# Weights stored in blocks in the order of SBUF, with shifted sections and work moved between engines

**Profiler page.** One profiled execution on the slowest core, in us unless ns is written; L12 is line 12 of the kernel. 1 busy time (PEld: TensorE's weight loads), 2 busy tenths in 40 slices (PEclk: granted clock), 3 DMA queues, 4 the chain that ended last, 5 costly groups with the idle time before them and its releaser, 6 DMA issues.

```text
span 873.5 us, 14981 instructions; the slowest of 8 cores (865.9 to 873.5 us)
## 1 busy us (share of the span) xinstructions
PE 813.2 (93%) x4791; PEld 404.4 (46%) x4791; DVE 415.8 (48%) x799; ACT 367.3 (42%) x731; POOL 215.1 (25%) x242
## 2 busy tenths in 40 slices
PE   1398889899999999999998999999999999999996
PEld 0244434744455544544444444444444444444474
DVE  1135938889578578753311354223343233433143
ACT  4257646756577647443222143431333412341131
POOL 5012523447346433521240310011000111001110
PEclk9999989979999999999999999999999999999999
DMA  9999764555679897999979430321003201021021
GB/s 166 176 157 203 113 140 88 136 147 149 200 174 196 184 210 161 144 198 208 229 158 170 126 108 1 121 98 49 25 1 120 98 32 41 1 87 55 29 74 50
DMA packets 72213, 105.31 MB, mean 121 GB/s; under 512 B 2964, under 2 KB 58076, under 8 KB 72136
## 3 DMA queue, kind: packets, MB, share of 16 engines
q0 software_dynamic: 39200, 40.96, 32.7%
q1 hardware_dynamic: 32936, 63.39, 22.1%
HBM read 120.71 MB, written 22.49 MB: 164 GB/s over the span
## 4 chain that ended last, share of the span: by engine, by line
PE 84%; DMA 8%; DVE 3%; issue 2%; POOL 1%; ACT 1%; another core or an unknown queue 0%; DVEq 0%; ACTq 0%; POOLq 0%
PE ps L505 82%; DMA W<-w_in 5%; DMA W<-w_down 3%; PE ps L516 2%; DVE csb L556 1%; POOL W L576 0%; DVE h L552 0%; POOL xr L576 0%; ACT rs L535 0%; POOL R L545 0%; POOL mx L576 0%; DVE mx L545 0%; DVE SS L545 0%; DVE mx L556 0%
## 5 line engine op out<-in xcount | busy, mean ns | idle before, releaser
L505 PE MATMUL ps<-h,W 128*128 128x512 bf16 (+1 forms) x2048 | 414.5, 361 | 3.9 <-DMA W<-w_in 1.7
L505 PEld LDWEIGHTS ps<-h,W 128*128 128x128 bf16 x2048 | 187.9, 98 | 208.6 <-issue 10.6
L505 PE MATMUL ps<-W,uT 128*128 128x512 bf16 (+1 forms) x1120 | 237.5, 373 | 2.6 <-DMA W<-w_down 2.6
L545 POOL TENSOR_TENSOR x<-x,tmpo 128x512 f32<-128x512 f32 x66 | 84.9, 1289 | 420.1 <-DVE tmpo L545 418.8
L535 ACT ACTIVATE sb<-ps 128x512 bf16<-128x512 f32 (+1 forms) x177 | 94.8, 538 | 206.8 <-PE ps L505 196.3
L505 PEld LDWEIGHTS ps<-W,uT 128*128 128x128 bf16 x1120 | 109.1, 98 | 126.4 <-issue 3.5
L545 DVE TENSOR_TENSOR uT<-sb,ps 128x512 bf16<-128x512 bf16 (+1 forms) x160 | 96.7, 607 | 129.6 <-ACT sb L535 124.5
L545 DVE TENSOR_TENSOR tmpo<-ps,G 128x512 f32<-128x512 f32 (+1 forms) x67 | 45.5, 681 | 153.2 <-PE ps L505 113.5
L535 ACT ACTIVATE nb<-x 128x1024 bf16<-128x1024 f32 x46 | 48.4, 1053 | 154.0 <-POOL x L545 61.6
L505 PE MATMUL ps<-W,mx 128*128 128x512 bf16 x256 | 58.6, 379 | 0.9 <-DVE SS L545 0.9
L552 DVE TENSOR_SCALAR h<-ps,modT 128x256 bf16<-128x256 bf16 x128 | 43.7, 404 | 26.5 <-PE ps L516 26.2
(11 more groups left out here) (149 smaller groups left out, 636.6 us busy)
## 6 DMA issues: line engine op xcount, KB each, us to landing
x<-x SPq DMA_DIRECT2D x51, 512.0 KB, 5.5
x<-xp SPq DMA_DIRECT2D x28, 512.0 KB, 7.5
W<-w_up POOLq DMA_DIRECT2D x8, 1024.0 KB, 24.9
W<-w_down POOLq DMA_DIRECT2D x8, 1024.0 KB, 32.0
yp<-x SPq DMA_DIRECT2D x16, 512.0 KB, 2.6
W<-w_in POOLq DMA_DIRECT2D x7, 1024.0 KB, 58.8
XA<-w_ada POOLq DMA_DIRECT2D x6, 1024.0 KB, 14.0
W<-w_ada POOLq DMA_DIRECT2D x4, 1024.0 KB, 13.9
```

What stands on the lines that cost most here:

```text
L505: ins = e.matmul(_r(o_), lhsT=_r(l_), rhs=_r(r_), start=st, stop=sp_, skip_group_check=True)
L545: return _c(lambda e: e.tensor_tensor(out=_r(out), in0=_r(in0), in1=_r(in1), op=op), cost)
```

**Old kernel.**

| | before |
|---|---|
| time, median of 2 runs | 887.72 us (873.88 to 901.55) |
| profiled execution | 875.38 us, span of its slowest core 873.5 us |
| TensorE busy, matmuls | 813.2 us (93%) |
| VectorE busy | 415.8 us (48%) |
| ScalarE busy | 367.3 us (42%) |
| GpSimd busy | 215.1 us (25%) |
| queue of the weights (software DMA) | 39,200 packets, 40.96 MB, 32.7% of 16 engines |
| other DMA (hardware queue) | 32,936 packets, 63.39 MB, 22.1% |
| chain that ended last | TensorE 84%, DMA 8%, VectorE 3% |

**Reference program.**

```python
h    = rms_norm(x) * (1 + sc1) + sh1            # sc, sh, g: silu(c) @ w_ada + b_ada, six parts of 1024
q, fz, i, g, gb, gc, hv = split(h @ w_in)       # w_in 1024 x 3584, parts of 512
logf = log(lb + (1 - lb) * sigmoid(fz));  k = (1 - lb) * sigmoid(-fz)
o, s = hgrn2_chunked(q, k, logf, i, s0)         # 4 heads, state 128 x 128
o    = o * rsqrt(mean(o*o) + eps) * g_onorm * silu(g)
y    = gb * causal_conv3(gc * hv)
x    = x + g1 * (concat(o, y) @ w_out)          # 1024 x 1024
h2   = rms_norm(x) * (1 + sc2) + sh2
x    = x + g2 * (square(relu(h2 @ w_up)) @ w_down)   # 1024 x 4096, 4096 x 1024
y    = rms_norm(x) * g_final
```

**Patch.** Every weight is rearranged on the host into blocks `[n][128][8][512]`: what one partition gets of a block lies in one run of 16 KB in DRAM, where it was eight rows of 2 KB before. The loads themselves stay: same blocks, same queue, same cast. The gate columns of the conditioning (`gate_cols`, four blocks) are computed as four column groups of 128 columns, on 32 rows each, with the bias loaded ahead. The 12 row scalings of the first norm that GpSimd did go to ScalarE, and the residual sums of `mixed` to VectorE. Those of `down_out` stay on GpSimd. The scheduler's cost model changes (a lock between VectorE and GpSimd on operations that read SBUF alone), and each section of the program gets a bias from a table.

```diff
+ORDER = {'n1': -275, 'n2': -30, 'n3': -285, 'm0': -40, 'm1': -45, 'm2': -85, 'm3': -100, 'ms': 30, 'smp': 0, 'ada': -170, 'ada4': 115, 'nn': 30, 'up0': 25, 'up1': -40, 'u1': 60, 'u2': -75, 'u3': 45, 'dn': 400}
...
+                if o.fn.lock:
+                    cost += max(0.0, locked["pool" if e == "dve" else "dve"] - t)
+                    locked[e] = t + cost
...
-    wada_d = din("w_ada", [1024, 6144]); bada_d = din("b_ada", [6144])
-    win_d = din("w_in", [1024, 3584]); ...
-    wout_d = din("w_out", [1024, 1024]); wup_d = din("w_up", [1024, 4096]); wdn_d = din("w_down", [4096, 1024])
+    wada_d = din("w_ada", [12, 128, 8, 512]); bada_d = din("b_ada", [6144])
+    win_d = din("w_in", [7, 128, 8, 512]); ...
+    wout_d = din("w_out", [2, 128, 8, 512]); wup_d = din("w_up", [8, 128, 8, 512]); wdn_d = din("w_down", [8, 128, 8, 512])
...
     def wv(w_ap, c0):
-        return w_ap.rearrange("(k p) n -> p k n", p=128)[:, :, c0:c0 + 512]
+        return w_ap[c0 // 512]
...
-        A("sp", f_dma(row[0:17, :], bada_d[b_ * 512:(b_ + 1) * 512].partition_broadcast(17)), r=names, w=[row], chan="auto")
-        A("pe", f_mm([(bk[0:17, :], scT[:, k, :], t[:, k, :], k == 0, k == 7) for k in range(8)]), r=names + ["scT"], w=[bk])
-        A("dve", f_tt(row[0:17, :], bk[0:17, :], row[0:17, :], ALU.add), r=[bk, row], w=[row])
+        A("pe", f_mm([(bk[32 * j:32 * j + 32, 0:128], sc32[:, k, :], t[:, k, j * 128:(j + 1) * 128], k == 0, k == 7)
+                      for k in range(8) for j in range(4)], tiles=3), r=names + ["scT"], w=[bk])
+        A("dve", f_tt(row[:, 0:128], bk[:, 0:128], gbias[:, gi, half, :], ALU.add), r=[bk] + [f"gb{gi}{j}" for j in range(4)], w=[row])
...
-        if pool:
+        if False:
             A("pool", f_tt(dst, src, c.to_broadcast([128, 1024]), ALU.mult, pool=True), r=[sname, cn], w=[dname])
         else:
             A("act", f_act(dst, src, AF.Copy, scale=c), r=[sname, cn], w=[dname])
...
-                A("pool", f_tt(x[:, half], x[:, half], o[:, :], ALU.add, pool=True), r=[x, o], w=[x])
+                A("dve", f_tt(x[:, half], x[:, half], o[:, :], ALU.add), r=[x, o], w=[x])
...
-    mixer(T[1], mid={0: sample, 1: lambda: norm1(T[2].subs, h0, "h0", ["W6"])})
-    mixed(T[0])
-    mixed(TS)
+    with later("u1"):
+        mixer(T[1], mid={0: lambda: at("smp", sample), 1: lambda: at("n2", norm1, T[2].subs, h0, "h0", ["W6"])})
+    at("m0", mixed, T[0])
+    at("ms", mixed, TS)
```

More of the change, by code:

```diff
@@ L1 @@
 import math
-from contextlib import ExitStack
+from contextlib import ExitStack, contextmanager
 import numpy as np
@@ L270, in arrange @@
         busy_to = cold_to = 0.0
+        locked = {"dve": 0.0, "pool": 0.0}
         queue = {"sp": [], "pool": [], "act": []}
@@ L480, in _, with _c @@
                 run("sp", t)
-def _c(fn, cost, nbytes=0):
+def _c(fn, cost, nbytes=0, lock=False):
     fn.cost = cost
+    fn.lock = lock
     fn.nbytes = nbytes
@@ L495, in _ps, with f_mm @@
     return isinstance(x, Lz) and x.v.name[0:3] == "ps#"
-def f_mm(specs):
+def f_mm(specs, tiles=1):
     specs = list(specs)
@@ L506, in fn @@
         return ins
-    return _c(fn, cost)
+    return _c(fn, cost / tiles)
 def f_tr(specs):
@@ L539, in f_tt @@
     n = _n(out)
-    cost = 0.16 + n * 0.00104
-    if pool:
[L542 to L545, removed]
+    return _c(lambda e: e.tensor_tensor(out=_r(out), in0=_r(in0), in1=_r(in1), op=op), 0.2 + n * 0.0019 if pool else 0.16 + n * 0.00104,
+              lock=pool or not (_ps(in0) or _ps(in1)))
 def f_ts(out, in0, s1, s2, op0, op1=None):
-    cost = 0.24 + _n(out) * (0.0006 if _ps(in0) else 0.001)
+    cost = 0.24 + _n(out) * 0.0006
+    lock = not _ps(in0)
     if op1 is None:
-        return _c(lambda e: e.tensor_scalar(out=_r(out), in0=_r(in0), scalar1=s1, scalar2=None, op0=op0), cost)
-    return _c(lambda e: e.tensor_scalar(out=_r(out), in0=_r(in0), scalar1=s1, scalar2=s2, op0=op0, op1=op1), cost)
+        return _c(lambda e: e.tensor_scalar(out=_r(out), in0=_r(in0), scalar1=s1, scalar2=None, op0=op0), cost, lock=lock)
+    return _c(lambda e: e.tensor_scalar(out=_r(out), in0=_r(in0), scalar1=s1, scalar2=s2, op0=op0, op1=op1), cost, lock=lock)
 def f_stt(out, in0, scalar, in1, op0, op1):
     return _c(lambda e: e.scalar_tensor_tensor(out=_r(out), in0=_r(in0), scalar=scalar, in1=_r(in1), op0=op0, op1=op1),
-              0.26 + _n(out) * (0.00085 if _ps(in0) or _ps(in1) else 0.00106))
+              0.22 + _n(out) * 0.00102, lock=not (_ps(in0) or _ps(in1)))
 def f_scan(out, d0, d1):
-    return _c(lambda e: e.tensor_tensor_scan(out=out, data0=d0, data1=d1, initial=0.0, op0=ALU.mult, op1=ALU.add), 0.16 + _n(out) * 0.00208)
+    return _c(lambda e: e.tensor_tensor_scan(out=out, data0=d0, data1=d1, initial=0.0, op0=ALU.mult, op1=ALU.add), 0.16 + _n(out) * 0.00208,
+              lock=True)
 def f_copy(out, in_):
@@ L596, in build_program @@
     cc_d = din("cc", [17, 1024]); lbnd_d = din("lbnd", [2, 512])
-    wada_d = din("w_ada", [1024, 6144]); bada_d = din("b_ada", [6144])
-    win_d = din("w_in", [1024, 3584]); wconv_d = din("w_conv", [3, 512]); gon_d = din("g_onorm", [512])
-    wout_d = din("w_out", [1024, 1024]); wup_d = din("w_up", [1024, 4096]); wdn_d = din("w_down", [4096, 1024])
+    wada_d = din("w_ada", [12, 128, 8, 512]); bada_d = din("b_ada", [6144])
+    win_d = din("w_in", [7, 128, 8, 512]); wconv_d = din("w_conv", [3, 512]); gon_d = din("g_onorm", [512])
+    wout_d = din("w_out", [2, 128, 8, 512]); wup_d = din("w_up", [8, 128, 8, 512]); wdn_d = din("w_down", [8, 128, 8, 512])
     gfin_d = din("g_final", [1024]); cF_d = din("constF", [128, NCF]); cB_d = din("constB", [128, 256])
@@ L694, in build_program @@
     ucarry = place("ucarry", [128, 4, 2], parts=4); ucar = place("ucar", [128, 4, 32]); uco = place("uco", [128, 4, 32])
-    scT = place("scT", [128, 8, 17], BF16)
+    sc32 = place("scT", [128, 8, 32], BF16); scT = sc32[:, :, 0:17]
+    gbias = place("gbias", [128, 2, 2, 128], region=False)
     g_lo = cur[0]
@@ L754, in wv @@
     def wv(w_ap, c0):
-        return w_ap.rearrange("(k p) n -> p k n", p=128)[:, :, c0:c0 + 512]
-    wdn_v = wdn_d.rearrange("(a k p) n -> a p k n", k=8, p=128)
+        return w_ap[c0 // 512]
     def load_w(dst, dname, src, prio=0, slack=0.0):
@@ L806, in build_program @@
       r=["kd0", "kd1", "cB"], w=[bk])
-    A("act", f_acopy(scT[:], bkb[:, 0:256].rearrange("p (a b) -> p a b", b=32)[:, :, 0:17]), r=[bk], w=["scT"])
+    A("dve", f_memset(sc32[:], 0.0), w=["scT"])
+    A("act", f_acopy(scT, bkb[:, 0:256].rearrange("p (a b) -> p a b", b=32)[:, :, 0:17]), r=[bk], w=["scT"])
     for i in range(2):
@@ L835, in gate_cols @@
         half = b_ % 2
+        gi = 0 if b_ < 6 else 1
         bk = bank()
         row = P.take("tmpo")
-        A("sp", f_dma(row[0:17, :], bada_d[b_ * 512:(b_ + 1) * 512].partition_broadcast(17)), r=names, w=[row], chan="auto")
-        A("pe", f_mm([(bk[0:17, :], scT[:, k, :], t[:, k, :], k == 0, k == 7) for k in range(8)]), r=names + ["scT"], w=[bk])
-        A("dve", f_tt(row[0:17, :], bk[0:17, :], row[0:17, :], ALU.add), r=[bk, row], w=[row])
-        gi = 0 if b_ < 6 else 1
-        A("sp", f_dma(gate_d[gi][:, half * 512:(half + 1) * 512], row[0:17, :], nbytes=34816), r=[row], w=[f"gate{gi}{half}"], chan="out")
+        A("pe", f_mm([(bk[32 * j:32 * j + 32, 0:128], sc32[:, k, :], t[:, k, j * 128:(j + 1) * 128], k == 0, k == 7)
+                      for k in range(8) for j in range(4)], tiles=3), r=names + ["scT"], w=[bk])
+        A("dve", f_tt(row[:, 0:128], bk[:, 0:128], gbias[:, gi, half, :], ALU.add), r=[bk] + [f"gb{gi}{j}" for j in range(4)], w=[row])
+        for j in range(4):
+            A("sp", f_dma(gate_d[gi][:, half * 512 + j * 128:half * 512 + (j + 1) * 128], row[32 * j:32 * j + 17, 0:128], nbytes=8704),
+              r=[row], w=[f"gate{gi}{half}{j}"], chan="out")
+    gates_of = lambda gi: [f"gate{gi}{half}{j}" for half in range(2) for j in range(4)]
     def gate_rows(gi, dst, dname):
-        A("sp", f_dma(dst, gate_d[gi][0].partition_broadcast(128), nbytes=524288), r=[f"gate{gi}0", f"gate{gi}1"], w=[dname], chan="auto")
+        A("sp", f_dma(dst, gate_d[gi][0].partition_broadcast(128), nbytes=524288), r=gates_of(gi), w=[dname], chan="auto")
     def gate_rows_s(gi, dst, dname):
         A("sp", f_dma(dst, gate_d[gi][1:17].unsqueeze(1).to_broadcast([16, 8, 1024]), nbytes=524288),
-          r=[f"gate{gi}0", f"gate{gi}1"], w=[dname], chan="auto")
+          r=gates_of(gi), w=[dname], chan="auto")
     def norm_rows(src, sname, dst, dname, col, pool):
@@ L1232, in wdn @@
     def wdn(dh, a):
-        load_w(W[WDN[dh][a]][:, :, :], [f"W{WDN[dh][a]}"], wdn_v[a][:, :, dh * 512:(dh + 1) * 512])
+        load_w(W[WDN[dh][a]][:, :, :], [f"W{WDN[dh][a]}"], wdn_d[2 * a + dh])
     for b_ in (0, 2, 1, 3):
@@ L1243, in build_program @@
     t, names = ADA[3]
```

(56 more changed lines are left out.)

**After the run.** The edit cost 2.0% of the run time.

The changed kernel is slower: the ratio to the kernel before is 1.0202, 95% interval 1.0171 to 1.0233, so it is slower beyond the interval, by about 2%. The profiled execution took 892.62 us (before: 875.38), its slowest core 891.1 us (before: 873.5). Many other executions were disturbed (lower clock on some pairs of cores), which is why the median of all, 915.65 us, lies above these; the ratio leaves them out.

The account below looks back on a forecast made before the run. The prediction took TensorE to bound the kernel nearly everywhere. Its sum was 875 - 9 (start) - 7 (100 to 200 us) + 1.5 (sums on VectorE) - 1 (gate columns), about 859 us; likeliest 858 us, range 843 to 872 us.

Parts of the forecast that it names:

- TensorE bounds the kernel: Nearly everywhere, as from 600 to 650 us: no matmul of 512 columns is removed, so gains come only where TensorE waits or runs slowly.
- Longer packets shorten the start by 9 us: At the start, the load of w_in: blocks give longer packets or kinder reads, 9 us off the 45.67 us.
- The new order and the moves give back 7 us: From 100 to 200 us: earlier norms, less GpSimd work and the new order return about 7 of 19 us.
- The 34 sums: Residual sums moved from GpSimd to VectorE: 23 us at 681 ns each, about ten where it is busy; 1 to 2 us lost.
- Gate columns: The four blocks of gate columns in the conditioning: worth 1 us at most.
- The rival, 886 us: Block reads bring nothing as eight cores pull the same bytes; 34 sums delay VectorE's chain, half on the path: 886 us.

**Why the prediction was wrong.**

The main cause: storing the weights in blocks made the weight queue's packets eight times as long (8 KB as written for 1 KB; the mean packet of the queue took 634 ns for 117 ns), and the other DMA queue, which carries x, the gates and the states, waits a turn for such a packet with each of its own. TensorE then stands behind late x and late gates: 33.9 us idle in four stretches, where the kernel before has 10.0 us, with a clock of 0.86 to 0.93 there. With only the storage put back and the same order of instructions, the changed kernel took 869.05 us, 0.9924 of the kernel before, in place of 1.0202, and the idle time in these stretches fell to 13.4 us. With blocks kept and only the packets made small again, by 16 unused words behind each row of 512, it took 865.12 us (0.99).

Point by point:

- *TensorE bounds the kernel, and only waits and a low clock can change the time.* Right. Between the changed kernel and the one with rows put back, the slowest core's span differs by 26.8 us: 20.4 us of it is idle time in the four stretches, and TensorE's busy time, for the same matmuls, is 814.3 against 808.0 us.
- *Longer packets shorten the start by 9 us, a fifth of the 45.67 us wait on w_in.* Mis-sized. The first projections began at 48.23 us before and at 46.68 us after: 1.6 us. (The 54.57 us that the prediction took for their start is a later group, on another block.) The fifth was a guess. The share of packet time beside it was no measure of throughput: in the first 60 us the 16 engines' share stood at 1.07 before, so packets overlapped, and with blocks it was 0.96 while the bytes moved rose only from 170 to 177 GB/s.
- *The step that failed: longer packets were counted as gain alone.* What they do to the other queue was not asked, though the prediction itself expected them, so its sum has no term for it; the term that was missing is the 26.8 us above. From 52 to 64 us the queues moved 274 and 273 packets, one for one, at about 680 ns a turn. Three loads of x issued near 65 us landed after 21.7 us; with small packets and the same order after 9.7 us. ScalarE takes its work in a fixed order, so one late load of x held it up for 11.2 us, and TensorE behind it.
- *The new order and the moves give back 7 us of the 19 lost from 100 to 200 us.* Right in size with short packets: with the rows put back, TensorE's idle time there is 5.5 us, 11.3 us before, and all the rest of the change gains 0.76%, about 7 us. With the long packets 10.1 us are idle there.
- *The 34 sums cost VectorE 23 us, of which 1 to 2 show.* They took about 746 ns each, not 681, but VectorE's busy time rose by 4.3 us only, as its other operations became shorter. No long wait of TensorE ends on VectorE: the longest is 2.0 us, before the projections begin.
- *Gate columns: 1 us at most.* Set without a reason, and too low where the packets are long, though not for their matmuls. They replace one store of 34 KB by four of 8.5 KB and put eight bias loads, in packets of 0.4 KB, ahead of x. Added to the kernel before with blocks, they took it from 0.9943 to 1.0243; taken out of the changed kernel, from 1.0202 to 1.0156. Both edits reordered the rest of the program as well, so neither difference is the price of the small transfers alone. In the kernel with rows put back they are present too and do no visible harm: the bias loads land in 6.1 us and not 19.2.
- *The rival, 886 us: blocks bring nothing, and the 34 sums delay VectorE.* It came near the time by luck, with the wrong mechanism. The blocks brought harm, and VectorE was not late.

The norm ahead of the second MLP tile shows the mechanism plainly. The chain that ended last, 440 to 490 us, of the changed kernel:

```profile
447.24 15.36 DMA x<-x
462.69 1.16 ACT nb L545 x2
...
465.75 12.04 DMA x<-x
477.88 1.16 ACT nb L545 x2
```

Five blocks of w_down are issued from 439 to 443 us and the x tiles for this norm right beside them, from 442 us. Two pairs of x take 15.36 and 12.04 us, one after the other, and TensorE waits 9.7 us. With rows put back and the same order, TensorE has no idle time from 440 to 500 us.

The causes do not add up piece by piece. Taking the new gate columns out of the changed kernel removes most of the idle time from 60 to 100 us and leaves 1.0156, since the hole near 475 us stays and another between 150 and 200 us is then made by late state loads. Blocks alone in the kernel before lose nothing (0.9943), though its x loads near 64 us take 20.6 us as well: there ScalarE had 3.7 us to wait, not 11.2, for no bias loads stood ahead of them. What stays open is which of the remaining moves has the x loads near 442 us issued beside the w_down loads; in the kernel before with blocks alone they began 11 us ahead of them. The biases of the scheduler are not the cause: with all of them zero the changed kernel took 905.8 us, more than with them, and TensorE was idle for 18.6 us from 440 to 500 us.

**What to carry to other kernels.**

The packet size of a bulk load also sets how long every other queue's packet waits for its turn on the same engine: the mean bulk packet took 117 ns with rows of 2 KB and 634 ns with runs of 16 KB. Where transfers on which the next stage depends run beside bulk loads, keep the bulk packets short (a few unused words behind each row are enough: 0.99 in place of 1.0202), and count the packets, not the bytes, of the small transfers. Two changes that are harmless alone can do harm together, when one uses up the slack that the other needs: blocks alone 0.9943, the rest alone 0.9924, both 1.0202. And where a scheduler orders the program, a small edit can reorder all of it: only the runs that kept every engine's order isolate the packets.

**What the runs showed of the hardware.**

- Two DMA queues with work on the same engines took turns packet by packet, whatever the bytes. With 8 KB weight packets they moved 274 against 273 packets in 12 us (1.99 and 0.11 MB). With 1 KB packets it was one for one as well: from 75 to 80 us of the kernel with rows put back, while x loads and weights ran together, 297 against 297 (0.30 and 1.09 MB). In the changed kernel the other queue had 113 turns in these 5 us. So what the packet size changed is the length of a turn, not the rule.
- Packets eight times as long raised the rate of the start hardly at all: 170 to 177 GB/s over the first 60 us.
- In the kernel before, 13 of VectorE's 17 scans over 512 columns took 1,216 to 1,228 ns each; the four that took longer, 1,472 to 2,625 ns, all ran beside sums or products on GpSimd. With GpSimd's busy time down from 215.1 to 138.9 us, the mean of all 17 scans fell from 1,422 to 1,266 ns, and that of the convolution taps of 512 columns from 836 to 779 ns, on unchanged shapes.
